# Experts in plain fp32 on four column groups of TensorE, 96 places each, with host-laid weights

## The edit

The experts' products become plain fp32 products with no halves of weights. Each expert has 96 places instead of 128, in three groups of 32. A product of 32 places writes 32 partitions of a bank and takes 32 of the array's 128 columns (one of four column groups). The first three column groups take the three groups of places with columns 0 to 511 (a 512-wide product) and 512 to 767 (256 wide); the fourth takes columns 768 to 1023 of all three groups of places, in three products 256 wide. The items are now "a" and "b" (gate and up together, for half of the 1024 rows each) and "d". The host stores each item as one block of 128 x 16 KB in the order of the slot. Passes for more tokens than places are now 3 times 8 in all instead of 2 times 8. ScalarE and VectorE no longer split weights, inputs, hidden values or results; they read the banks in column-group pieces (Silu in four pieces, the output in five, with `META` and `GC` holding the gates of each group of places on partitions 96 to 127 too).

```diff
-CAP = 128
+CAP = 96
+CG = 32
...
+            def columns(wide_, narrow, xs, ws, first, last_):
+                for g in range(3):
+                    mm(wide_[CG * g:CG * g + CG, :], lhsT=xs[:, CG * g:CG * g + CG], rhs=ws[0], start=first, stop=last_,
+                       skip_group_check=True)
+                for g in range(2):
+                    a = mm(wide_[96:P, 256 * g:256 * g + 256], lhsT=xs[:, CG * g:CG * g + CG], rhs=ws[2],
+                           start=first and g == 0, stop=last_, skip_group_check=True)
+                for g in range(3):
+                    mm(narrow[CG * g:CG * g + CG, 0:256], lhsT=xs[:, CG * g:CG * g + CG], rhs=ws[1], start=first, stop=last_,
+                       skip_group_check=True)
+                return a, mm(narrow[96:P, 0:256], lhsT=xs[:, 2 * CG:3 * CG], rhs=ws[2], start=first, stop=last_,
+                             skip_group_check=True)
...
-                        hl = part(n)
                         for a in range(4):
-                            k = 4 * j + a
-                            last = three(p[0:CAP, :], (XG[:, 0, k], XG[:, 1, k]),
-                                         [w_[:, a * 512:(a + 1) * 512] for w_ in hl], k == 0, k == KT - 1)
+                            k = a + 4 * (kind == "b")
+                            wide_, last = columns(ab[0], ab[1], XG[:, k], (s[:, a, 512:D], s[:, a, 0:256], s[:, a, 256:512]),
+                                                  k == 0, k == KT - 1)
...
-                        hl = part(n)
-                        for f in (2 * j, 2 * j + 1):
-                            for b in range(2):
-                                o = f % 2 * D + b * 512
-                                last = three(acc[b][0:CAP, :], (AT[c % 2][:, 0, f], AT[c % 2][:, 1, f]),
-                                             [w_[:, o:o + 512] for w_ in hl],
-                                             c == 0 and f == 0, c == NC_E - 1 and f == 3)
+                        pe.wait_ge(full[e_slot(q)], turn.weights(e_need(q)))
+                        s = at(e_slot(q) * SLOT, 4, D)
+                        for f in range(4):
+                            end = c == NC_E - 1 and f == 3
+                            wide_, last = columns(acc[0], acc[1], AT[c % 2][:, f],
+                                                  (s[:, f, 0:512], s[:, f, 512:768], s[:, f, 768:D]), c == 0 and f == 0, end)
...
-            def hi(n, q_turn):
-                q, j = n // 2, n % 2
-                if j == 0:
-                    act.wait_ge(full[e_slot(q)], q_turn.weights(e_need(q)))
-                ac(w_hi(n), at(e_slot(q) * SLOT + j * HALF, HALF), ACT.Copy).then_inc(S("hi"), 1)
...
-            def lo(turn, n):
-                q, j = n // 2, n % 2
-                dve.wait_ge(S("hi"), turn.count("hi", n + 1))
-                tt(LO[e_slot(q)][:, j * HALF:(j + 1) * HALF], at(e_slot(q) * SLOT + j * HALF, HALF), w_hi(n).bitcast(fp),
-                   ALU.subtract).then_inc(S("lo"), 1)
...
-                    sp.dma_start(slot.rearrange("p (k n) -> p k n", n=512), src).then_inc(full[e_slot(q)], 16)
+                sp.dma_start(at(e_slot(q) * SLOT, SLOT),
+                             w["l1_moe"][bass.ds(e, 1), q].rearrange("e p x -> p (e x)")).then_inc(full[e_slot(q)], 16)
```

More of the change, by code:

```diff
@@ L91, in trunk @@
         ident = take_c(P)
-        iota = take_c(CAP)
+        iota = take_c(P)
         gT = take_c(G_ROWS)
@@ L197, in trunk @@
         sq1 = at(B0 + 2048, D)
-        HI = hi_lo("w_hi", HT0, NH, HALF)
         LO = [hi_lo(f"w_lo{n}", n * SLOT, SLOT) for n in range(NSLOT)]
[L201 to L206, removed]
+        XG, AT = at(C0, KT, CAP), (at(C0 + KT * P, 4, CAP), at(C0 + KT * P + 4 * P, 4, CAP))
+        mo = cut(CT0 + 5 * 2048, B0 + 6144)
+        PICK, SG1 = mo(TM, P), mo(512)
+        PICK = PICK[:, :, 0:CAP]
         HID = SG1
-        YRHL = hi_lo("yr_hl", mo0 + TM * CAP + 512, 2, D)
-        PICKTR = hi_lo("pick_t", mo0 + TM * CAP + 512 + 2 * D, T)
-        AT1 = hi_lo("at1_hl", mo0 + 3072, 2, 4, CAP)
+        PICKTR = mo(T)
+        mo(2 * D)
         LG, SEL, RNK, EX, POS0 = (mo(TM, NE) for _ in range(5))
@@ L301, in trunk @@
         PER = {"main": [4, 4, 3, 3, 1, 1, NC_E + 1, 1], "over": [4, 4, 3, 3, 1, 1, NC_E + 1, 5]}
[L305 to L310, removed]
+        ends_bank = {q: items[q] for q in range(NI) if items[q][0] == "b" or items[q] == ("d", NC_E - 1)}
+        TALLY = {"xrow": (0, 16), "slip": (0, 64), "spread": (0, 1), "part_used": (0, NI - len(ends_bank)), "y_stored": (0, 16)}
         class Turn:
@@ L353, in read_out, with part_free @@
             eng.wait_ge(bank_free[b], n + 1 if turn is None else turn.value(n + 1, turn.per[b]))
[L356 to L370, removed]
+        FLIP_AT = {items.index(("d", c - 1)): c for c in range(1, NC_E - 1)}
+        FLIP_AT[items.index(("a", 1))] = 0
+        SC_AT = {2 + r: (r // TM, r % TM) for r in range(2 * TM)}
+        GT_AT = items.index(("b", 3))
+        XG_AT = items.index(("d", NC_E - 2))
+        def part_free(eng, q, turn, key):
+            if q in ends_bank:
+                kind, c = ends_bank[q]
+                got(eng, (key, "y", 1) if kind == "d" else (key, "gu", c, 1), turn)
             else:
-                eng.wait_ge(S("part_used"), turn.count("part_used", sum(r not in ends_bank for r in range(n + 1))))
+                eng.wait_ge(S("part_used"), turn.count("part_used", sum(r not in ends_bank for r in range(q + 1))))
         fparts, f_last = [], {}
@@ L971, in expert @@
                 entry = list(uses)
[L972 to L975, removed]
+                for q in range(NI):
+                    kind, c = items[q]
+                    if q < 2:
+                        pe.wait_ge(bank_free[7 - q], turn.value(entry[7 - q], turn.per[7 - q]))
                     if kind == "d":
-                        if j == 0:
-                            read_out(pe, (key, "aT", c), turn)
-                            if c == 0:
-                                acc = [unit(pe, (key, "y", b), 4 + b, turn) for b in range(2)]
-                        hl = part(n)
-                        for f in (2 * j, 2 * j + 1):
-                            for b in range(2):
-                                o = f % 2 * D + b * 512
-                                last = three(acc[b][0:CAP, :], (AT[c % 2][:, 0, f], AT[c % 2][:, 1, f]),
-                                             [w_[:, o:o + 512] for w_ in hl],
-                                             c == 0 and f == 0, c == NC_E - 1 and f == 3)
-                                if c == NC_E - 1 and f == 3:
-                                    ready(last, (key, "y", b))
-                    else:
-                        if j == 0:
-                            p = unit(pe, (key, "gu", c, "gu".index(kind)), 2 * (c % 2) + "gu".index(kind), turn)
-                        hl = part(n)
@@ new lines, in expert @@
+                        read_out(pe, (key, "aT", c), turn)
+                        if c == 0:
+                            acc = [unit(pe, (key, "y", b), 4 + b, turn) for b in range(2)]
+                        pe.wait_ge(full[e_slot(q)], turn.weights(e_need(q)))
[4 more added lines that the diff above has]
+                                                  (s[:, f, 0:512], s[:, f, 512:768], s[:, f, 768:D]), c == 0 and f == 0, end)
+                            if end:
+                                ready(wide_, (key, "y", 0))
+                                ready(last, (key, "y", 1))
+                            if q == XG_AT and f == 2:
+                                flip(NC_E - 1)
+                    else:
+                        if kind == "a":
+                            ab = [unit(pe, (key, "gu", c, b), 2 * (c % 2) + b, turn) for b in range(2)]
+                        pe.wait_ge(full[e_slot(q)], turn.weights(e_need(q)))
+                        s = at(e_slot(q) * SLOT, 4, D)
@@ new lines, in expert @@
+                            if k == KT - 1:
+                                ready(wide_, (key, "gu", c, 0))
+                                ready(last, (key, "gu", c, 1))
+                    if q not in ends_bank:
+                        last.then_inc(S("part_used"), 1)
+                    if key == "over" and q in SC_AT:
+                        scatter(turn, key, turn, *SC_AT[q])
+                    if q in FLIP_AT:
+                        flip(FLIP_AT[q])
+                    if q == XG_AT:
@@ L1135, in rest @@
                     if key == "main" and q == NSLOT + 5:
-                        sp.dma_start(results[bass.ds(i, 1)].rearrange("e p d -> p (e d)"), YF).then_inc(S("y_stored"), 16)
+                        sp.dma_start(results[bass.ds(i, 1)].rearrange("e p d -> p (e d)"), YF[0:CAP]).then_inc(S("y_stored"), 16)
                     if q == NSLOT + 2:
                         sp.wait_ge(S("slips"), 2 * TM * 16)
```

(152 more changed lines are left out.)

77 lines of the change are left out of this document (22 added, 55 removed).

## The computation

```python
N_EXPERTS, TOP_K, D_FF_EXPERT = 8, 2, 3584

def moe_swiglu(h, w_router, w_gate, w_up, w_down):
    ht = h.reshape(t, d)                                  # t = 256, d = 1024
    top_vals, top_idx = lax.top_k((ht @ w_router).astype(jnp.float32), TOP_K)
    gates = jax.nn.softmax(top_vals, axis=-1)
    flat_e = top_idx.reshape(-1)
    order = jnp.argsort(flat_e)
    tok = order // TOP_K
    xs = ht[tok]
    group_sizes = jnp.bincount(flat_e, length=N_EXPERTS).astype(jnp.int32)
    g = lax.ragged_dot(xs, w_gate, group_sizes)
    u = lax.ragged_dot(xs, w_up, group_sizes)
    y = lax.ragged_dot(jax.nn.silu(g) * u, w_down, group_sizes)
    y = y * gates.reshape(-1)[order][:, None].astype(y.dtype)
    return jax.ops.segment_sum(y, tok, num_segments=t).reshape(bsz, s, d)
```

## Baseline

| what | value |
|---|---|
| time, median of 3 | 1416.78 us |
| span of the profiled execution | 1415.8 us |
| PE busy, whole span | 1393.3 us (98%) |
| VectorE / ScalarE busy | 1149.6 us (81%) / 965.2 us (68%) |
| share of L442 in the chain that ended last | 81% |
| stretch 560 to 900 us: PE busy, granted clock, GB/s | 340.00 of 340 us, 1.00, 388 |
| stretch 900 to 1300 us: PE busy, granted clock, GB/s | 400.00 of 400 us, 1.00, 379 |
| highest rate in the page's 40 slices | 397 GB/s |
| experts' weights: time of a 2 MB load, issue to landing | 9.2 to 9.3 us |

### Profiler output for the unedited kernel

The page is one execution under the profiler, slowest core; times in us unless marked ns, Lnnn a source line. Parts: engine busy times, 40 slices in busy tenths (PEclk is TensorE's granted clock), DMA queues, the critical chain, the costliest instruction groups (busy, mean ns, idle before and its releaser), DMA issues.

```text
span 1415.8 us, 20009 instructions
## 1 busy us (share of the span) xinstructions
PE 1393.3 (98%) x7562; PEld 1165.3 (82%) x7562; DVE 1149.6 (81%) x1153; ACT 965.2 (68%) x938; POOL 104.5 (7%) x122
## 2 busy tenths in 40 slices
PE   7999999999999999999999999999999999999998
PEld 4687899998868788888888888888888888888886
DVE  6885555555777998998898898899889889889985
ACT  5356544443775877877877787787787778777773
POOL 1743000000200500000000000000000000000110
PEclk9999999999999999999999999999999999999999
DMA  8447799543336899999999999999999999999991
GB/s 237 154 75 290 249 346 349 205 163 126 119 120 238 300 397 393 393 396 397 386 392 388 375 376 394 376 365 396 383 364 392 385 372 377 394 377 365 371 370 57
DMA packets 200900, 445.97 MB, mean 315 GB/s; under 512 B 18482, under 2 KB 27568, under 8 KB 200752
## 3 DMA queue, kind: packets, MB, share of 16 engines
q1 hardware_dynamic: 199008, 440.13, 85.4%
q0 software_dynamic: 1280, 4.20, 1.1%
q10 hardware_dynamic: 560, 0.94, 0.3%
HBM read 421.69 MB, written 21.01 MB: 313 GB/s over the span
## 4 chain that ended last, share of the span: by engine, by line
PE 90%; ACT 2%; ACTq 1%; issue 1%; DVE 0%; DVEq 0%
PE bank L442 81%; PE bank L464 3%; PE bank L721 1%; PE bank L546 1%; ACTq L1045 1%; PE bank L672 1%; PE bank L647 1%; ACT work L1441 0%; ACT w_hi L1606 0%; PE bank L929 0%; PE bank L690 0%; PE bank L950 0%; PE bank L905 0%; PE bank L470 0%; PE bank L699 0%
## 5 line engine op out<-in xcount | busy, mean ns | idle before, releaser
L2096 DVE TENSOR_TENSOR w_lo<-ring,w_hi 128x2048 fp32r<-128x2048 f32 x336 | 764.5, 2290 | 94.0 <-ACT w_hi L1606 92.6
L1606 ACT ACTIVATE w_hi<-ring 128x2048 fp32r<-128x2048 f32 x336 | 640.1, 1918 | 119.4 <-PE bank L442 117.2
L442 PE MATMUL bank<-w_hi,xg_hl 128*128 128x512 f32 x1792 | 557.0, 392 | 0.0
L442 PEld LDWEIGHTS bank<-w_hi,xg_hl 128*128 128x128 f32 x1792 | 332.8, 188 | 67.2
L442 PE MATMUL bank<-w_lo,xg_hl 128*128 128x512 f32 x896 | 349.4, 390 | 0.0
L442 PE MATMUL bank<-w_hi,at_hl 128*128 128x512 f32 x896 | 277.5, 391 | 0.0
L442 PEld LDWEIGHTS bank<-w_lo,xg_hl 128*128 128x128 f32 x896 | 168.1, 188 | 35.7
L442 PEld LDWEIGHTS bank<-w_hi,at_hl 128*128 128x128 f32 x896 | 167.0, 188 | 34.0
L442 PE MATMUL bank<-w_lo,at_hl 128*128 128x512 f32 x448 | 174.5, 390 | 0.0
L1969 DVE TENSOR_TENSOR fpart_hl<-ring,fpart_hl 128x1024 fp32r<-128x1024 f32 x66 | 80.5, 1224 | 75.1 <-ACT fpart_hl L1511 74.9
L442 PE MATMUL bank<-ht_hl,fpart_hl 128*128 128x256 f32 x1056 | 128.0, 283 | 0.0
(11 more groups left out here) (269 smaller groups left out, 1039.6 us busy)
## 6 DMA issues: line engine op xcount, KB each, us to landing
ring<-in_l_moe_w_gate SPq DMA_DIRECT2D x56, 2048.0 KB, 9.3
ring<-in_l_moe_w_up SPq DMA_DIRECT2D x56, 2048.0 KB, 9.2
ring<-in_l_moe_w_down SPq DMA_DIRECT2D x56, 2048.0 KB, 9.2
ring<-in_l_ffn_w_gate SPq DMA_DIRECT2D x5, 2048.0 KB, 13.7
ring<-in_l_ffn_w_up SPq DMA_DIRECT2D x5, 2048.0 KB, 16.6
ring<-in_l_ffn_w_down SPq DMA_DIRECT2D x5, 2048.0 KB, 15.5
buckets<-work SPq DMA_DIRECT2D x17, 512.0 KB, 16.4
results<-work SPq DMA_DIRECT2D x17, 512.0 KB, 12.6
```

The source lines that it names most:

```text
L442: last = mm(p, lhsT=xs[a], rhs=ws[b], start=start and q == 0, stop=stop and q == 2, **kw)
L1606: ac(w_hi(n), at(e_slot(q) * SLOT + j * HALF, HALF), ACT.Copy).then_inc(S("hi"), 1)
L2096: tt(LO[e_slot(q)][:, j * HALF:(j + 1) * HALF], at(e_slot(q) * SLOT + j * HALF, HALF), w_hi(n).bitcast(fp), ALU.subtract).then_inc(S("lo"), 1)
```

## Expected

TensorE was taken to bound the expert stage: steps 26 us less (906 to 880), first expert 3 us earlier, about 2 us given back for changes between transposes and groups; 1417 - 27 = 1390 us, range 1362 to 1440.

## On the chip

The kernel now needs 0.78% more time.

The kernel took 1428.26 us after the change (median of 4 runs, 1426.49 to 1429.6) against 1416.74 us before (median of 4 as well); the ratio is 1.0078, with a 95% interval of 1.0064 to 1.0093. It became 11.5 us slower. The profiled execution has a span of 1427.9 us.

The account below looks back on a forecast made before the run.

Parts of the forecast that it names:

- TensorE bounds the experts' stage: Expert stage, 500 to 1350 us: TensorE's groups have no idle time; ScalarE and VectorE, cutting weights into halves, are off the path.
- Four column groups run at once: Expert stage: nine plain fp32 products a step on four groups take about 1.31 us, not 1.35; stage 880 us, 26 less.
- The short burst of 32-wide products at 107 to 110 us: L699, evidence that four groups overlap: 96 records of 128 columns in 2.8 us, 29 ns each against 0.11 us.
- Changing between column groups and whole-array transposes costs about 2 us: Expert stage: switching between transposes and groups gives about 2 us back; the transposes, a little narrower, keep their 40 us.
- The first expert starts 3 us earlier: Start of the expert stage: 3 us gained, as no halves are made ahead of the first expert.
- The loads come at about 390 GB/s and do not take over: Weight queue: must deliver about 390 GB/s, had 379 to 388 with slices of 397; gets close but should not take over.
- The way to slower: Each expert step: unequal widths make groups wait, leaving one 256-column record alone, 148 us more, 1538 us; slower overall 0.22.
- passes for more tokens than places: Experts with over 96 tokens: repeated passes would cost far more; no size in us given.

## Afterwards

### Why the prediction was wrong

The prediction was 1390 us, 27 us faster; the kernel took 1428.26 us against 1416.74, 11.5 us slower. That is inside the range given, 1362 to 1440 us, but on the other side of the kernel before. The main cause is that the new products make TensorE's loop over the experts too long to be held from trip to trip (3,096 instructions a trip instead of 1,080, counting the records of products and transposes and their weight loads). Each of the 7 jumps back then waits 3.6 to 5.2 us for instructions, and the granted clock of 0.50 behind the wait adds to it. With TensorE's program for the experts written out instead of looped, and nothing else changed, the kernel took 1382.46 us: the jumps cost 45.8 us and turn a gain of 34 us into a loss of 11.5.

Point by point:

- *TensorE bounds the experts' stage, and taking the halves of the weights off ScalarE and VectorE pays little.* TensorE did remain the bound: in the written-out kernel it was busy for 120.00 of 120 us in each of three stretches. No run tried the removal of the halves alone.
- *Four column groups run at once, so a step (the work on 128 x 1024 weights) takes 1.31 us instead of 1.35.* Right, and a little better. Before, three products started every 0.68 us, 1.36 us a step; after, a step took 1.29 us, and on the whole array the same fp32 work took 1.72 us. 672 steps went from 914 to 867 us, 47 us less where the prediction had 26. The short burst of 32-wide products at 107 to 110 us, from which the prediction took it that four groups run at once, was a sound witness for the long stage.
- *Changing between column groups and whole-array transposes costs about 2 us, and the transposes keep their 40 us.* Mis-sized. Four transposes take 0.65 us out of the groups' time and 0.33 us on the whole array, 0.32 us more for a change; with some 64 changes that is 20 us. The stage without jumps was 911.6 us (457.6 to 1369.2), 45 us over its steps; before it was about 949 us, 35 us over them. So transposes and changes together took 10 us more than before, not 2.
- *The first expert starts 3 us earlier.* It did not: with the products on column groups, its first product came at 457.6 to 460.3 us in the four kernels that have them, before at 456.8. TensorE was not idle ahead of that product before the change, so the halves were not what it waited for. (With whole-array products it came at 453.6: the gather of tokens just ahead took 3.77 us there against 5.85 in the written-out kernel, at a mean granted clock of 0.98 against 0.61.)
- *The loads come at about 390 GB/s and do not take over.* Right: the written-out kernel averaged 394 GB/s from 900 to 1300 us, with slices of 430, and the load queue still waited for TensorE (723.7 us from 500 to 1350 us). The wait that the prediction read before the change, 505.6 us, was that of the gate and up loads alone; with the down loads it was 724.7 us, so the queue had more room than it said.
- *The end of one expert and the start of the next cost nothing.* This was never said, only assumed by adding steps and transposes, and it is the step that failed. The stage had no idle time at the borders before, so the sum had no term for them, and the number of TensorE's instructions a trip, which the change nearly triples, was not asked about. The term is 45.8 us: 31.9 us idle, and 13.9 us left for the steps at the halved clock behind the gaps.
- *The way to slower: records of 256 columns left alone by unequal widths, 1538 us.* It did not happen; steps were even at 1.29 us apart from those at the slow clock. Nor were passes for more tokens than places run.

The stage's terms from the traces are 47 us less for the steps, 10 us more for transposes and changes and 47 us more for jumps (958.2 against 911.6 us), and the stage began 2 us later: 12 us more, against 11.5 measured. Without the jumps the forecast of 1390 us would have been only 8 us off (1382.46), but in part by luck: the steps gained 21 us more than forecast, the changes and the later start took some 12 us of that back.

That the jump is a matter of length and not of column groups was shown on the kernel before the change: with two experts a trip (2,160 instructions, counted the same way) it fetched instructions inside the loop and took 1428.03 us against 1417.58, with idle gaps of 2.15 to 2.73 us at its three jumps. With one expert a trip, written out or looped, it took 1417 us either way. That the wait is for the fetch was shown after the change: with the jump named ahead, the packet that the restart follows started 0.6 to 1.8 us before the last product's end instead of 0.7 to 2.2 us after it, the gaps fell from 31.9 to 12.2 us in all and the kernel took 1392.24 us. Late weights and a hand-over of data between experts, the other ways to such a gap, stayed as they were when the loop was written out, and the gaps went. Bodies of 1,080 instructions were held and one of 2,160 was not; where between them the limit lies, no run shows. What the host's new layout of the weights did by itself was not tried.

### What to carry to other kernels

When a change splits products into more and smaller ones, count the instructions of the loop body beside the columns: crossing what TensorE holds (somewhere between the 1,080 and the 2,160 instructions of these runs) brought a cost at every jump back, 3.5 us with 2,160 and 6.5 us with 3,096, and the granted clock was 0.50 behind all gaps of 2.73 us and more and 1.00 behind those of 2.40 us and less. It showed as idle time released by "issue" at the loop's period, with instruction packets inside the loop; writing the loop out removed it (1382.46 us), and naming the jump ahead removed most of it (1392.24 us). Mixing column groups with whole-array transposes had a price at each change, 0.32 us, so make few of them.

### What the hardware showed that was not expected

- A jump back to code that TensorE no longer held left it idle for 3.6 to 5.2 us, with the granted clock at 0.50 to 0.54 afterwards, 6.5 us in all; the same code written out eight times, without a jump, was fetched 16 KB at a time every 9 us with no cost (TensorE busy for 120.00 of 120 us).
- TensorE went on 2.8 to 3.1 us after the start of the last 16 KB packet ahead of its restart, in the looped kernel after the change, in the kernel before it with two experts a trip, and with the jump named ahead alike. The gap's length followed from when that packet started: 0.7 to 2.2 us after the last product had ended (gaps of 3.6 to 5.2 us), 0.2 to 0.6 us before it (2.15 to 2.73 us) and 0.6 to 1.8 us before it (1.25 to 2.37 us).
- Four column groups of 32 places were four times as fast as the same records would be in a row, by an estimate. The 18 records of a step would take 6 x 0.43 + 12 x 0.215 = 5.2 us one after another (the 0.43 us is measured on the whole array, and the 0.215 us for 256 columns is half of it), and took 1.29 us.
- Four transposes cost 0.65 us between column groups and 0.33 us between whole-array products.
